# Rotary partners exchanged on VectorE, and a prologue that takes the parts of x in another order, in a four-layer float32 kernel

### What does this kernel compute?

```python
def rope(x, positions):
    half = HEAD_DIM // 2                      # HEAD_DIM = 64
    inv_freq = ROPE_THETA_2 ** (-jnp.arange(half, dtype=jnp.float32) / half)
    ang = positions.astype(jnp.float32)[:, None] * inv_freq[None, :]
    cos = jnp.cos(ang)[None, :, None, :]
    sin = jnp.sin(ang)[None, :, None, :]
    xf = x.astype(jnp.float32)
    x1, x2 = xf[..., :half], xf[..., half:]
    return jnp.concatenate([x1 * cos - x2 * sin, x2 * cos + x1 * sin], axis=-1).astype(x.dtype)

def hybrid_mixer(x, w_in, ...):
    z = x @ w_in                              # 1024 -> 2048 columns
    sc_b, sc_c, sc_h, q, k, v, cc_a, cc_gate = jnp.split(z, IN_OFFSETS, axis=-1)
    y_sc = sc_b * depthwise_conv(sc_c * sc_h, sc_conv_w)            # 3 taps
    q = rope(q.reshape(b, s, N_Q_HEADS, HEAD_DIM), positions)       # 8 heads
    k = rope(k.reshape(b, s, N_KV_HEADS, HEAD_DIM), positions)      # 2 heads, each for 4 heads of q
    y_att = banded_window_attention(q, k, v, attn_sink)             # window of 128
    u = depthwise_conv(cc_a * jax.nn.sigmoid(cc_gate), cc_conv_w) + cc_conv_b   # 31 taps, 256 channels
    y_cc = jax.nn.silu(layer_norm(u, cc_ln_g, cc_ln_b))
    return jnp.concatenate([y_sc, y_att, y_cc], axis=-1) @ w_out
```

### What was edited?

There are three parts. In the mixer the columns of the weights are ordered on the host so that a rotary partner lies 16 partitions away in the same group of 32, and so that tile t of q holds one head of each head of k. The partner then comes from a `stream_shuffle` on VectorE, and the moves by product (one for each of four tiles of q, four for k, in each mixer) are gone; k is rotated once instead of in two copies, and some taps of the convolution stand at other places in VectorE's order. In the prologue ScalarE makes the high parts of all tiles of x before it squares any, VectorE makes all low parts ahead of its small table work, and the sum of squares on TensorE moves from inside chunk 1 to behind chunk 2. The constants are loaded without the matrices.

```diff
@@ -97,6 +97,9 @@
     return [fill_row(h, c) + (N_T if is_gate(h, c) else 0) for h in range(HEADS) for c in range(N_FILL)]
 
 T2_SB, T2_SC, T2_SH, T2_Q, T2_K, T2_V, T2_CA, T2_CG = 0, 2, 4, 6, 10, 11, 12, 14
+HEAD_DIMS = [*range(0, 16), *range(32, 48), *range(16, 32), *range(48, 64)]
+HEAD_PAIRS = [h for t in range(4) for h in (t, t + 4)]
+PARTNER2 = [m + 16 if m < 16 else m - 16 for m in range(32)]
 CC_TAPS = 31
 IN_TILES = (12, 14, 13, 15, 6, 10, 11, 7, 8, 2, 4, 9, 3, 5, 0, 1)
...
@@ -626,29 +626,29 @@
                     act(w_hi[:, 0, 0:half_k].rearrange("p a b -> p (a b)"), raw[:, 0, 0:half_k * P],
                         ACT.Copy).then_inc(s_halfh, 1)
                     eng.wait_ge(s_first, 16)
-                    first_high(0)
+                    for k in range(3):
+                        first_high(k)
                     eng.wait_ge(s_raw[0], 16)
                     eng.wait_ge(s_used, 1)
                     act(w_hi[:, 0, half_k:].rearrange("p a b -> p (a b)"), raw[:, 0, half_k * P:],
                         ACT.Copy).then_inc(s_whi, 1)
-                    first_high(1)
-                    square(s_x[0], 16, 0, 0)
-                    first_high(2)
-                    square(s_x[1], 16, 1, 1)
-                    first_high(3)
-                    square(s_x[2], 16, 2, 2)
+                    for k in range(3, 6):
+                        first_high(k)
                     split_hi(0, 1)
-                    first_high(4)
-                    first_high(5)
-                    square(s_x[3], 16, 3, 3)
-                    first_high(6)
-                    first_high(7)
-                    for k in range(4, KT):
+                    for k in range(6, KT):
+                        first_high(k)
+                    for k in range(KT):
                         square(s_x[k], 16, k, k)
+                        if k == 5:
+                            split_hi(1, 0)
                     eng.wait_ge(s_pre, 1)
                     act(small[:, 16:32], small[:, 0:16], ACT.Exp).then_inc(s_sin, 1)
+                    split_hi(1, 1)
                     eng.wait_ge(s_eps, 16)
-                statistics(2 * L, p_proj)
+                    rstd_of(0, ps[7], D_MODEL, 0)
+                    split_hi(2, 0)
+                else:
+                    statistics(2 * L, p_proj)
 
                 def front_exp(h):
                     hh = L * HEADS + h
@@ -696,9 +696,13 @@
                 front_exp(0)
                 eng.wait_ge(s_lamp, L + 1)
                 act(small[:, 36:38], ps[6][:, 0:2], ACT.Exp).then_inc(s_lame, 1)
-                split_hi(p_proj + 2, 0)
-                front_logs(0)
-                split_hi(p_proj + 2, 1)
+                if L:
+                    split_hi(p_proj + 2, 0)
+                    front_logs(0)
+                    split_hi(p_proj + 2, 1)
+                else:
+                    split_hi(p_proj + 2, 1)
+                    front_logs(0)
                 front_k(0)
                 split_hi(p_proj + 3, 0)
                 split_hi(p_proj + 3, 1)
...
@@ -1248,17 +1251,18 @@
                     tt(w_lo[:, 0, 0:half_k].rearrange("p a b -> p (a b)"), raw[:, 0, 0:half_k * P],
                        w_hi[:, 0, 0:half_k].rearrange("p a b -> p (a b)").bitcast(F32), ALU.subtract).then_inc(s_halfl, 1)
                     eng.wait_ge(s_first, 16)
-                    h_lo_of(0, 0, 0, lambda k: par(par1, 0, C_AN + k))
+                    for k in range(3):
+                        h_lo_of(0, k, k, lambda k: par(par1, 0, C_AN + k))
                     eng.wait_ge(s_whi, 1)
                     tt(w_lo[:, 0, half_k:].rearrange("p a b -> p (a b)"), raw[:, 0, half_k * P:],
                        w_hi[:, 0, half_k:].rearrange("p a b -> p (a b)").bitcast(F32), ALU.subtract).then_inc(s_wlo, 1)
-                    for k in range(1, 4):
+                    for k in range(3, KT):
                         h_lo_of(0, k, k, lambda k: par(par1, 0, C_AN + k))
+                    split_lo(0, 1)
                     bounds()
-                    split_lo(0, 1)
-                    for k in range(4, KT):
-                        h_lo_of(0, k, k, lambda k: par(par1, 0, C_AN + k))
+                    split_lo(1, 0)
                     turns()
+                    split_lo(1, 1)
                     bounds_out()
 
                 tt(small[:, 34:36], par1[:, L, C_LAM:C_LAM + 4:2], par1[:, L, C_LAM + 1:C_LAM + 4:2],
@@ -1336,11 +1340,13 @@
                         eng.wait_ge(s_rstd, 2 * L + 1)
                     take(T_HEAD[j * 2 + s], ps[2 * (j == 1) + s])
 
-                split_lo(p_proj + 1, 0)
-                if L == 0:
+                if L:
+                    split_lo(p_proj + 1, 0)
+                else:
                     angles()
                 first(0, 0)
-                split_lo(p_proj + 1, 1)
+                if L:
+                    split_lo(p_proj + 1, 1)
                 first(0, 1)
                 eng.drain()
                 if L:
@@ -1728,20 +1734,20 @@
                     tt(mixed[:, MIXED[k][1], :], src, mixed[:, MIXED[k][0], :].bitcast(F32),
                        ALU.subtract).then_inc(q_mlo, 1)
 
-                def rotate_k(g):
-                    eng.wait_ge(q_ksw, L * 2 + g + 1)
-                    tt(kk2[:, g, :], ps[(2, 3)[g]][:], cos2[:], ALU.mult)
-                    tt(ktmp[:, g, :], ps[(5, 4)[g]][:], sin2[:], ALU.mult)
-                    eng.drain()
-                    tt(kk2[:, g, :], kk2[:, g, :], ktmp[:, g, :], ALU.add).then_inc(q_q, 1)
+                def rotate(dst, part, tile):
+                    eng.wait_ge(s_bank, bank0 + IN_TILES.index(tile) + 3)
+                    eng.stream_shuffle(part[:], row(M, tile), PARTNER2)
+                    tt(dst[:], row(M, tile), cos2[:], ALU.mult)
+                    eng.drain()
+                    tt(part[:], part[:], sin2[:], ALU.mult)
+                    eng.drain()
+                    tt(dst[:], dst[:], part[:], ALU.add).then_inc(q_q, 1)
+
+                def rotate_k():
+                    rotate(kk2, ktmp, T2_K)
 
                 def rotate_q(t):
-
-                    eng.wait_ge(q_qsw, L * QB + t + 1)
-                    tt(q2[t % 2][:], row(M, T2_Q + t), cos2[:], ALU.mult)
-                    tt(qtmp[:], ps[6 + t % 2][:], sin2[:], ALU.mult)
-                    eng.drain()
-                    tt(q2[t % 2][:], q2[t % 2][:], qtmp[:], ALU.add).then_inc(q_q, 1)
+                    rotate(q2[t % 2], qtmp, T2_Q + t)
 
                 def masked_max(p):
                     j, t = p % 2, p // QB
@@ -1767,15 +1773,14 @@
                 convolve(2)
                 split_chunk(in0 + 5)
                 gated(1)
-                convolve(4)
+                convolve(2)
                 split_chunk(in0 + 6)
-                convolve(5)
-                eng.wait_ge(s_const2, 64)
+                convolve(2)
+                eng.wait_ge(s_const2, 48)
                 rotate_q(0)
                 split_chunk(in0 + 7)
-                convolve(2)
-                rotate_k(0)
-                rotate_k(1)
+                convolve(1)
+                rotate_k()
                 split_chunk(in0 + 8)
 
                 for p in range(PAIRS + 1):
...
@@ -1859,8 +1865,6 @@
                     for i, k in enumerate(order):
                         if halves and i == CHUNK // 2:
                             eng.wait_ge(s_wlo, pair0 * 2 + s + 3)
-                        if sums_after == (s, i):
-                            sums()
                         if s == 0:
                             eng.wait_ge(s_hlo, split0 + i + 1)
                         last = three(banks[s][:], s, k, h_hi[:, k, :], h_lo[:, k, :], i == 0, i == KT - 1)
@@ -1958,12 +1962,15 @@
                     stats(2 * L)
 
                 first_pair(p_proj, ps[0:2], 8 * 3 * L, DOWN_ORDER if L else IN_ORDER, proj_bank, proj_sums,
-                           0 if L else (1, 6))
-                eng.wait_ge(s_lam, L + 1)
-                mm(ps[6][:, 0:2], ones[:], small[:, 34:36], start=True, stop=True).then_inc(s_lamp, 1)
+                           0 if L else None)
                 for s in range(2):
                     eng.wait_ge(s_wlo, (p_proj + 1) * 2 + s + 3)
                     chunk(ps[2 + s][:], s).then_inc(s_used, 1)
+                    if s == 0:
+                        if L == 0:
+                            proj_sums()
+                        eng.wait_ge(s_lam, L + 1)
+                        mm(ps[6][:, 0:2], ones[:], small[:, 34:36], start=True, stop=True).then_inc(s_lamp, 1)
                 def late_sum(h):
                     hh = L * HEADS + h
                     eng.wait_ge(g_osq, hh + 1)
@@ -2237,34 +2244,11 @@
                 def in_chunk(n):
                     eng.wait_ge(s_wlo, in0 + n + 3)
                     if n >= 4:
-                        eng.wait_ge(s_bank, bank0 + n - 1)
+                        eng.wait_ge(s_bank, bank0 + (n - 1 if n < 6 else n + 1))
```

(72 more changed lines are left out.)

### What does the profiler show before the change?

How to read it: one execution, slowest core, us unless ns; L and a number is a source line. 1 busy time by engine, 2 the same in 40 slices (tenths; PEclk the granted TensorE clock), 3 DMA queues, 4 the chain that set the end, 5 groups by cost and what they waited for, 6 DMA issues and landing times.

```text
span 3527.2 us, 44539 instructions
## 1 busy us (share of the span) xinstructions
PE 3496.0 (99%) x15988; PEld 2807.1 (80%) x15988; DVE 1957.2 (55%) x2518; ACT 1381.9 (39%) x1951; POOL 467.6 (13%) x321
## 2 busy tenths in 40 slices
PE   9999999999999999999999999999999999999998
PEld 6777888888777788888888877788878887678886
DVE  7888544425888654433543587533263328873324
ACT  4555433323555443323332366433143224653223
POOL 3333010001333110002100211100020003030002
PEclk9999999999999999999999999999999999999999
DMA  3112322223212222223332222222222222122222
GB/s 119 64 61 71 108 96 95 95 96 119 67 65 66 96 96 95 95 98 105 99 97 95 90 66 66 90 95 95 95 90 95 95 96 85 54 76 97 95 98 99
DMA packets 88386, 315.35 MB, mean 89 GB/s; under 512 B 10064, under 2 KB 10576, under 8 KB 88016
## 3 DMA queue, kind: packets, MB, share of 16 engines
q1 hardware_dynamic: 85824, 305.68, 26.5%
q10 hardware_dynamic: 2448, 8.13, 0.7%
HBM read 309.58 MB, written 4.19 MB: 89 GB/s over the span
## 4 chain that ended last, share of the span: by engine, by line
PE 88%; DVE 8%; DVEq 2%; ACT 1%; issue 1%; DMA 0%; ACTq 0%; SPq 0%
PE ps L1841 22%; PE ps L1843 21%; PE ps L1842 21%; PE sc L1841 5%; PE sc L1843 5%; PE sc L1842 5%; DVE w_lo L1118 2%; PE ps L2016 1%; DVE h_lo L1595 1%; PE sc L2088 1%; DVEq L1453 1%; ACT w_hi L542 1%; PE sc L2293 1%; DVEq L1619 1%; PE ps L1942 1%
## 5 line engine op out<-in xcount | busy, mean ns | idle before, releaser
L1118 DVE TENSOR_TENSOR w_lo<-raw,w_hi 128x1024 fp32r<-128x1024 f32 x573 | 738.4, 1289 | 1117.0 <-ACT w_hi L542 1116.4
L542 ACT ACTIVATE w_hi<-raw 128x1024 fp32r<-128x1024 f32 x573 | 606.9, 1059 | 1429.9 <-PE ps L1843 774.3
L1841 PE MATMUL ps<-h_hi,w_hi 128*128 128x512 f32 x2576 | 1047.8, 407 | 10.5 <-DVE h_lo L1128 5.4
L1843 PE MATMUL ps<-h_hi,w_lo 128*128 128x512 f32 x2576 | 1005.3, 390 | 0.0
L1842 PE MATMUL ps<-h_lo,w_hi 128*128 128x512 f32 x2576 | 1005.2, 390 | 0.0
L1841 PEld LDWEIGHTS ps<-h_hi,w_hi 128*128 128x128 f32 x2576 | 484.4, 188 | 142.7 <-issue 42.7
L1843 PEld LDWEIGHTS ps<-h_hi,w_lo 128*128 128x128 f32 x2576 | 484.1, 188 | 103.1
L1842 PEld LDWEIGHTS ps<-h_lo,w_hi 128*128 128x128 f32 x2576 | 485.3, 188 | 95.4 <-issue 7.7
L1841 PE MATMUL ps<-hid_hi,w_hi 128*128 (+1 forms) x792 | 309.7, 391 | 0.0
L1843 PE MATMUL ps<-hid_hi,w_lo 128*128 (+1 forms) x792 | 308.2, 389 | 0.0
L1842 PE MATMUL ps<-hid_lo,w_hi 128*128 (+1 forms) x792 | 308.2, 389 | 0.0
(11 more groups left out here) (320 smaller groups left out, 4344.3 us busy)
## 6 DMA issues: line engine op xcount, KB each, us to landing
raw<-wts SPq DMA_DIRECT2D x573, 512.0 KB, 3.3
x<-xT ACTq DMA_DIRECT2D x1, 2048.0 KB, 8.4
parked<-x ACTq DMA_DIRECT2D x8, 256.0 KB, 2.0
x<-parked ACTq DMA_DIRECT2D x1, 2048.0 KB, 8.2
outT<-x SPq DMA_DIRECT2D x8, 256.0 KB, 2.1
x<-xT SPq DMA_DIRECT2D x5, 256.0 KB, 6.5
x<-xT ACTq DMA_DIRECT2D x3, 256.0 KB, 4.7
raw<-wts SPq DMA_DIRECT2D x2, 256.0 KB, 4.8
```

The lines of the kernel that those rows point to most:

```text
L542: act(w_hi[:, s].rearrange("p a b -> p (a b)"), raw[:, s, :], ACT.Copy).then_inc(s_whi, 1)
L1118: tt(w_lo[:, s].rearrange("p a b -> p (a b)"), raw[:, s, :], w_hi[:, s].rearrange("p a b -> p (a b)").bitcast(F32), ALU.subtract).then_inc ...
L1841: mm(out, w_hi[:, s, b, :], hi, start=start, stop=False, skip_group_check=True)
L1843: return mm(out, w_lo[:, s, b, :], hi, start=False, stop=stop, skip_group_check=True)
```

### How fast was the old version?

| what | before |
|---|---|
| median of 3 runs | 3530.0 us (3529.89 to 3530.82) |
| the profiled execution, its own time | 3529.0 us |
| its span in the trace | 3527.2 us |
| TensorE matmul busy | 3496.0 us (99%) |
| VectorE busy | 1957.2 us (55%) |
| ScalarE busy | 1381.9 us (39%) |
| GpSimd busy | 467.6 us (13%) |
| mean granted TensorE clock | 0.998 |
| TensorE's share of the chain that ended last | 88% |
| VectorE's share of that chain | 8% |

### What happened to the run time?

The edit hardly moved the run time (-0.23%).

| what | before | after |
|---|---|---|
| median | 3530.1 us (12 runs, 3529.4 to 3531.0) | 3521.8 us (12 runs, 3521.6 to 3524.1) |
| ratio, 95% interval | | 0.9977 (0.9970 to 0.9985) |
| the profiled execution, its own time | 3529.0 us | 3522.4 us |
| its span in the trace | 3527.2 us | 3520.6 us |
| TensorE matmul busy | 3496.0 us | 3484.5 us |

The account below looks back on a forecast made before the run. TensorE, 99% busy, was taken as the bound, with VectorE becoming the limit for part of the mixer. Prologue 5 us plus mixers 9 us gave 14 us, so 3516 us, range 3507 to 3524.

Parts of the forecast that it names:

- That what leaves TensorE's queue shortens the kernel, as long as the other engines keep step: Whole kernel: TensorE is 99% busy, so work removed from it saves time; eight moves of 0.86 us leave each mixer.
- That VectorE, which waited only 4.6 us and does 1.9 us more, becomes the limit: Mixer: VectorE waited 4.6 us in 100 us, takes on some 1.9 us, and limits part of the stage.
- That VectorE would need about 97 us in place of 100, and that 4.5 us are left for each mixer: Mixer: TensorE needs 93 us, VectorE about 97, output chunks cover some lag; gain 4.5 us each, 9 in both.
- That chunk 0 ends near 15.7 us, 6.5 us sooner, and 5 us of this are kept: Prologue: low parts of x run before GpSimd's squares, chunk 0 ends near 15.7 us; about 6.5 us gained, 5 kept.
- The other side (3534 us): Mixers and first head: VectorE already sets the pairs' pace, pays 1.9 us per mixer, prologue gain lost; about 3534 us.

### Why was the prediction right in its direction and too large in its size?

**The main cause.** The gain is small because the change takes 6.9 us in each mixer from TensorE and gives VectorE more to do, and VectorE then sets the pace of the mixer. The proof is a pair of runs: leaving 6 taps of the convolution (about 5 us of VectorE's time) out of each mixer made the changed kernel 6.7 us faster (3521.8 to 3515.2 us), and the kernel before not measurably faster (3530.2 to 3529.4 us). Before the change VectorE waited 2.9 us for scores in 100 us of the mixer and after it not once.

**That what leaves TensorE's queue shortens the kernel, as long as the other engines keep step: the condition failed.** 8 float32 products of 0.86 us left each mixer, 13.8 us in both, as forecast. TensorE's busy time fell by 11.5 us over the kernel. The mixers became 1.5 and 1.2 us shorter in the traces, and 3.0 us in both when the mixer's part of the change was run alone (3527.2 against 3530.2 us).

**That VectorE, which waited only 4.6 us and does 1.9 us more, becomes the limit: right.** A rotation of q takes 2.75 us instead of 1.97 us, which for four tiles is 3.1 us more, and k takes 1.2 us less (one rotation of 2.75 us for two of 1.97 us): 1.9 us more in each mixer.

**That VectorE would need about 97 us in place of 100, and that 4.5 us are left for each mixer: the term that was too large.** The 4.5 us are 3 us that VectorE was to gain up to the end of the pairs, and 1.5 us more that the output chunks behind them were to cover. The 3 us did not come. From the mixer's start to VectorE's last pair it took 109.45 us before and 109.64 us after. The working took all of VectorE's waits as gone, 4.6 us. Only the 2.9 us for TensorE's scores went. The waits for ScalarE's high parts of the weights stayed and grew from 1.7 to 2.5 us, and 0.7 us of others came, so 3.2 us of waits were left, and VectorE's busy time grew by 1.4 us beside them. With six taps put back at their places of before, 1.4 us of waits were left and VectorE reached its last pair after 108.20 us, 1.3 us sooner, which is still not 3. Behind the pairs 1.6 us came back (21.1 against 19.5 us), close to the 1.5 us that had been put down without a row for it. In the sum that term is 9 us, where 2.7 to 3.0 us were measured, and this accounts for the whole miss of 5.7 us (14 forecast, 8.3 measured).

**Where it goes among the pairs.** VectorE's pairs of mixer 1 grew from 84.25 to 88.78 us. Six taps of 0.83 us with their drain moved in from the front, 5.0 us; three rotations with one operation more each, 2.3 us; and 2.9 us of waits for scores are gone: 5.0 + 2.3 - 2.9 = 4.4 us, against a growth of 4.5 us. The moved taps look like the culprit in this sum, but they are not. With all of them put back at their places the pairs took 84.57 us and the kernel 3523.0 us, no less than the 3521.8 us of the changed one. The rotated k then came later, TensorE waited 2.7 us for it, and the 1.6 us behind the pairs did not come back. So VectorE's sum over the whole mixer counted, and not the place of these taps.

**That chunk 0 ends near 15.7 us, 6.5 us sooner, and 5 us of this are kept: right.** Chunk 1 started at 16.3 us, 6.0 us sooner. The prologue's part alone gave 5.0 us (3524.7 against 3529.7 us); its chunk 1 started at 15.5 us. The traces keep 4.2 us with both parts, as one tile of x came later from its DMA in that execution. The reason was right as well: the low parts of x beside GpSimd's additions took 1.7 us each, and ahead of them 0.71 to 0.75 us. The Trainium skill, SBUF — State Buffer, section "Who interferes with whom", says that a VectorE instruction with two inputs in SBUF contends with a GpSimd instruction that reads SBUF. The trace agrees, with 1.7 against 0.75 us for such an instruction. The prediction left out one thing in this stage: after the idle time TensorE's granted clock was down, to a mean of 0.57 from 14 to 22 us, and it is 1.00 there after the change. This was not part of the gain: before the change each of the last four tiles' products began 0.05 to 0.14 us behind the end of their low part (16.73, 18.32, 20.00 and 21.68 us), so VectorE set the pace there, even at the lower clock.

**What was given back.** GpSimd's additions did not go away. They now run from 15.5 to 25.6 us beside VectorE's work on the positions, where three operations take 1.36 us each instead of 0.43 to 0.48 us, and TensorE waits 2.4 us for a bank. With five of the six additions left out that wait was gone, but the time was the same (3522.3 us): a wait of 2.7 us, instead of 0.8 us, came two chunks later, for a low part that stands behind work for the first head in VectorE's order.

**The other side (3534 us)** did not come about. It would have taken a VectorE that already set the pace before, and the run of the kernel before with 6 taps less, which was not measurably faster, excludes that.

### What carries over to other kernels?

When one engine is at 99% and another at 89% in the same stage, moving work from the first to the second can be worth little. By the sum it is at most the second's waits less the work it takes on, here 4.6 - 1.9 = 2.7 us of the 6.9 us removed in each mixer. Sort these waits by whom they are for. In the changed kernel only those for the relieved engine went, which leaves 2.9 - 1.9 = 1.0 us; those for a third engine stayed. Measured were 1.2 to 1.5 us, between the two sums. What comes back behind the stage is not a gain to be added on top: it was 1.6 us in the changed kernel and nothing with the taps put back, and the mixer was as long in both. A cheap test of who sets the pace is to leave a little of one engine's work out of both kernels: if the time follows in one and not in the other, the limit has moved. The Trainium skill, Perfetto Trace Analysis, section "Optimization Strategy", says that the most-contended engine can change over a kernel's regimes. In this case one change moved it from TensorE to VectorE in the mixer alone, which VectorE's mean of 56% over the whole span does not tell.

### What did the runs show of the hardware that was not expected?

The float32 products of 128x512 with a matrix of moves take 0.86 us from one start to the next, and the shuffle of the same tile on VectorE 0.62 us until the next operation starts (0.73 us by itself), so that an exchange of partners on VectorE costs 0.78 us with one more drain: nearly what it saves on TensorE. After four idle microseconds of TensorE in the old prologue its matmuls, 0.23 us apart at full clock, were 0.42 us apart at the least from 16.7 to 21.0 us. With the low parts coming only every 1.7 us, that lower clock cost no time.
